# Two more slots for the weight stream of a latent-attention and state-space layer on eight cores

**Trace summary.** The page is one execution under the profiler, slowest core; times in us unless marked ns, Lnnn a source line. Parts: engine busy times, 40 slices in busy tenths (PEclk is TensorE's granted clock), DMA queues, the critical chain, the costliest instruction groups (busy, mean ns, idle before and its releaser), DMA issues.

```text
span 286.7 us, 4788 instructions; the slowest of 8 cores (280.9 to 286.7 us)
## 1 busy us (share of the span) xinstructions
PE 269.8 (94%) x1658; PEld 173.3 (60%) x1658; DVE 157.8 (55%) x254; ACT 84.1 (29%) x139; POOL 122.8 (43%) x145
## 2 busy tenths in 40 slices
PE   7799999999799999999999989999998799999982
PEld 3466666778378487586585769986952343435321
DVE  1678729983206168299869799988421125203003
ACT  2879533035320131410120441203452014300001
POOL 3313787988887982939769791000001000000000
PEclk9999999999999999999999999999999999999998
DMA  4999979879999897995895879407999999999992
GB/s 79 314 328 290 351 256 325 254 190 258 338 295 346 220 341 233 303 325 177 212 382 127 244 265 365 153 2 216 279 375 304 325 337 342 339 344 334 351 343 88
DMA packets 21878, 78.49 MB, mean 274 GB/s; under 512 B 10080, under 2 KB 10080, under 8 KB 14688
## 3 DMA queue, kind: packets, MB, share of 16 engines
q1 hardware_dynamic: 21856, 78.21, 84.6%
HBM read 73.74 MB, written 4.46 MB: 273 GB/s over the span
## 4 chain that ended last, share of the span: by engine, by line
PE 62%; DMA 24%; SPq 7%; DVE 2%; issue 2%; ACT 1%; DVEq 0%; ACTq 0%
PE ps L1221 13%; DMA late<-in_late 11%; PE ps L1183 8%; PE ps L1185 8%; PE ps L1184 8%; DMA more_raw<-in_units 5%; SPq L435 5%; PE ps L1255 5%; DMA w_raw<-in_units 4%; DMA x_cols<-in_x_cols 4%; PE ps L1284 3%; PE ps L1286 3%; PE ps L1285 3%; PE ps L1436 3%; PE ps L1239 2%
## 5 line engine op out<-in xcount | busy, mean ns | idle before, releaser
L1183 PE MATMUL ps<-h_hi,w_hi 128*128 128x512 f32 x128 | 51.6, 403 | 2.3 <-DVE w_lo L868 1.5
L1185 PE MATMUL ps<-h_hi,w_lo 128*128 128x512 f32 x128 | 50.0, 391 | 0.0
L1184 PE MATMUL ps<-h_lo,w_hi 128*128 128x512 f32 x128 | 49.9, 390 | 0.0
L868 DVE TENSOR_TENSOR w_lo<-w_raw,w_hi 128x512 fp32r<-128x512 f32 (+3 forms) x20 | 28.0, 1413 | 31.6 <-ACT w_hi L537 31.2
L1221 PE MATMUL ps<-w_raw,h_own 128*64 128x512 f32 (+1 forms) x192 | 37.1, 526 | 2.0 <-DMA w_raw<-in_units 2.0
L1183 PEld LDWEIGHTS ps<-h_hi,w_hi 128*128 128x128 f32 x128 | 24.0, 188 | 14.4 <-issue 9.9
L808 POOL TENSOR_TENSOR cw<-bbar,powers 128x512 f32<-128x512 f32 x16 | 24.6, 1537 | 18.6 <-PE ps L1239 17.3
L1185 PEld LDWEIGHTS ps<-h_hi,w_lo 128*128 128x128 f32 x128 | 24.0, 188 | 5.2
L1184 PEld LDWEIGHTS ps<-h_lo,w_hi 128*128 128x128 f32 x128 | 24.1, 188 | 4.5
L811 POOL TENSOR_TENSOR cw<-cw,tmp 128x512 f32<-128x512 f32 x16 | 24.9, 1554 | 2.3
L1221 PEld LDWEIGHTS ps<-w_raw,h_own 128*64 128x64 f32 x192 | 12.9, 136 | 19.4 <-issue 17.4
(11 more groups left out here) (208 smaller groups left out, 412.9 us busy)
## 6 DMA issues: line engine op xcount, KB each, us to landing
w_raw<-in_units SPq DMA_DIRECT2D x40, 1024.0 KB, 12.2
more_raw<-in_units SPq DMA_DIRECT2D x11, 1024.0 KB, 27.4
w_whole<-in_units SPq DMA_DIRECT2D x4, 1024.0 KB, 22.9
u_scratch<-ev SPq DMA_DIRECT2D x8, 480.0 KB, 9.2
u<-u_scratch SPq DMA_DIRECT2D x8, 480.0 KB, 10.3
x_cols<-in_x_cols SPq DMA_DIRECT2D x7, 512.0 KB, 12.1
w_raw<-in_first SPq DMA_DIRECT2D x8, 256.0 KB, 9.7
w_raw<-in_units SPq DMA_DIRECT2D x2, 960.0 KB, 9.4
```

The costliest lines, as they stand in the source:

```text
L868: v.tensor_tensor(lo(w)[:, cols], raw(w)[:, cols], hi(w)[:, cols].bitcast(F32), ALU.subtract).then_inc(S.lo_done, 1)
L1183: pe.matmul(o, s_hi, m_hi, start=start, stop=False)
L1184: pe.matmul(o, s_hi, m_lo, start=False, stop=False)
L1185: return pe.matmul(o, s_lo, m_hi, start=False, stop=stop)
```

**Old kernel.**

| what | us |
|---|---|
| time, median of 3 | 290.0 (288.31 to 290.06) |
| profiled execution | 288.55 |
| its span on the slowest core (core 0) | 286.7 |
| spans of the eight cores | 280.9 to 286.7 |
| PE busy | 269.8 (94%) |
| DVE / ACT / POOL busy | 157.8 / 84.1 / 122.8 |
| moved by DMA | 78.49 MB, mean 274 GB/s |

**Reference program.**

```python
D_MODEL, SEQ, DEPTH = 2048, 512, 1       # 8 heads, latents of 512 (query) and 256 (key/value), rope 64
def _layer(x, positions, ...):
    h = _rms_norm(x, g_pre)
    proj = h @ w_in
    c_q, c_kv, k_rope, gate_mla, u_ssm, gate_ssm = split(proj, [512, 768, 832, 1856, 2880])
    mla_out = _mla(c_q, c_kv, k_rope, positions, g_q, w_uq, g_kv, w_ukv)     # causal latent attention
    ssm_out = _s5(u_ssm, ...)       # complex diagonal scan per 16 channels, gelu, then y @ w_glu:
                                    # val * sigmoid(gate)
    mixed = concatenate([mla_out * silu(gate_mla), ssm_out * silu(gate_ssm)])
    return x + _rms_norm(mixed @ w_out, g_post)
```

**Modification.** Two slots, `beside_raw`, are laid over the turned matrices `mats`, `u2` and part of `ev`. They are free once `ckv0` has been used, which is behind the last `chunk_inputs`, and they take only units up to the end of the gate. What lay there and is written in the same time moves: the key latents `lat_kv` to the SBUF of `h_own`, the products and turned values of the key rotation (`k_mul`, `k_rot`) to the SBUF of the state-space outputs. The gate's four units are split in two entries, and the first two are fetched ahead of `ckv2`, no longer behind it. By the rule of `place`, they get the two new slots. TensorE's wait for the gate activation `gs_s`, which frees PSUM bank 3, moves from ahead of the first key chunk to ahead of its first product in bank 3.

```diff
-         ("ckv1", 1), ("uq", 3), ("uk", 1), ("ckv2", 1), ("gate", 4), ("val", 4), ("osa", 4), ("osb0", 1),
+         ("ckv1", 1), ("uq", 3), ("uk", 1), ("ckv2", 1), ("gate0", 2), ("gate1", 2), ("val", 4), ("osa", 4), ("osb0", 1),
...
-         "gm7", "gs0", "u7", "gs1", "gs2", "gs3", "gs4", "gs5", "gs6", "gs7", "ckv0", "ckv1", "uq", "uk", "ckv2",
-         "gate", "val", "osa", "osb0", "osb1", "uv", "osb2", "osb3", "oma", "omb")
+         "gm7", "gs0", "u7", "gs1", "gs2", "gs3", "gs4", "gs5", "gs6", "gs7", "ckv0", "ckv1", "uq", "uk", "gate0",
+         "ckv2", "gate1", "val", "osa", "osb0", "osb1", "uv", "osb2", "osb3", "oma", "omb")
...
-SLOTS = RING + HRING + MORE
+BESIDE = 2
+SLOTS = RING + HRING + MORE + BESIDE
...
-    free.update({s: last("ckv2") for s in range(RING + HRING, SLOTS)})
+    free.update({s: last("ckv2") for s in range(RING + HRING, SLOTS - BESIDE)})
+    free.update({s: last("ckv0") for s in range(SLOTS - BESIDE, SLOTS)})
     loads = [0] * SLOTS
     for w in LOAD:
-        s = min((n for n in free if n < RING or w not in NTH), key=lambda n: (free[n], n))
+        s = min((n for n in free if n < RING or (w not in NTH and (n < SLOTS - BESIDE or w <= last("gate1")))),
+                key=lambda n: (free[n], n))
...
         h_own = sb("h_own", [P, KT, OWN], at_h_own)
+        lat_kv = sb("lat_kv", [P, TT, KVR], at_h_own)
...
         braw = sb("braw", [P, 2, PAIRS, GC], at_mats)
-        lat_kv = sb("lat_kv", [P, TT, KVR], at_mats)
+        beside_raw = sb("beside_raw", [P, BESIDE, UNIT], at_mats)
...
-        k_mul = sb("k_mul", [P, 4, TT, HALF], at_ev)
-        k_rot = sb("k_rot", [P, TT, 2, ROPE], at_ev + 2048)
...
+        k_rot = sb("k_rot", [P, TT, 2, ROPE], at_sall + 8192)
         mix = sb("mix", [P, KT, OWN], at_sall + 12288)
+        k_mul = sb("k_mul", [P, 4, TT, HALF], at_sall + 12288)
...
-            act.wait_ge(S.w_used, last("gate") + 1)
+            act.wait_ge(S.w_used, last("gate1") + 1)
...
                     for t in range(TT):
+                        if k == 0 and t == TT - 1:
+                            pe.wait_ge(S.gs_done, 1)
                         mm = product(k, t)
...
             pe.wait_ge(S.y_sum, 4)
-            pe.wait_ge(S.gs_done, 1)
```

More of the change, by code:

```diff
@@ L402, in raw @@
                 return w_whole[:, n - RING]
-            return more_raw[:, n - RING - HRING]
+            if n < SLOTS - BESIDE:
+                return more_raw[:, n - RING - HRING]
+            return beside_raw[:, n - SLOTS + BESIDE]
         def lo(w):
@@ L1406, in _ @@
             for i in range(4):
-                rows(FIRST["gate"] + i, y_t, 2 * i, 4, 2, i == 0, i == 3)
+                rows(FIRST[f"gate{i // 2}"] + i % 2, y_t, 2 * i, 4, 2, i == 0, i == 3)
             pe.wait_ge(S.y_sum, BATCHES)
@@ L1529, in _units @@
         put(FIRST["val"] + i, tiles(w_glu, slice(0, CH))[:, 2 * i:2 * i + 2])
-        put(FIRST["gate"] + i, tiles(w_glu, slice(CH, 2 * CH))[:, 2 * i:2 * i + 2])
+        put(FIRST[f"gate{i // 2}"] + i % 2, tiles(w_glu, slice(CH, 2 * CH))[:, 2 * i:2 * i + 2])
         for c, (m, s) in enumerate((("oma", FIRST["osa"] + i), ("omb", FIRST[f"osb{i}"]))):
```

**Predicted.** Behind about 183 us TensorE and the weight fetch, side by side, were taken as the bound. Terms 3.4 + 2.0 + 1.0 = 6.4 us, cut to 6.0 as the stream is only 6.1 earlier: 284.0 us, range 281.5 to 287.2.

**After the run.** The kernel now needs 1.1% less time.

| what | before | changed |
|---|---|---|
| time, median of 7 | 288.47 (287.75 to 290.06) | 285.96 (283.51 to 286.70) |
| profiled execution | 288.55 | 285.60 |
| span of the slowest core | 286.7 (core 0) | 283.7 (core 1) |
| spans of the eight cores | 280.9 to 286.7 | 277.3 to 283.7 |
| PE busy | 269.8 (94%) | 271.1 (96%) |

The ratio is 0.9892, 95% interval [0.9862, 0.9922]: 1.1% faster, or 3.1 us between the means (288.87 and 285.74) and 2.5 us between the medians. Forecast were 284.0 us and a saving of 6.0.

What follows compares the result with a forecast made beforehand.

Steps and rivals of the forecast that it cites:

- 6.1 were forecast: Saturated weight fetch: two units moved into the idle stretch, 2.1 MB at 341 GB/s, make the stream 6.1 us earlier.
- The size of the waits: Waits for units, by matmul starts: 3.4 us at gate and value, near 2.0 us for the last two waits.
- The moved wait: Ahead of the key projection: TensorE gets back 1.0 us for the gate activation, hidden behind the first key matmuls.
- The rival of the prediction: Third key chunk lands at 203 us, TensorE loses 2.5 us, stream no earlier: 292.5 us; chance of slower 0.03.

**Why the prediction was right in direction and half as large in effect.**

**The main cause.** Two new slots let two 1 MB units move into a stretch in which the weight fetch was idle for want of a free slot: from 183.5 to 192 us the fetch ran at 109 GB/s before and at 272 after, on the slowest core of each. The stream behind it is earlier: the last weight unit lands 112.7 us behind the start of a core's last gate unit of its own tokens before and 106.0 us after, 6.7 us sooner, where 6.1 were forecast. TensorE's waits for weight units, 1.9 to 4.0 us a core before (more by the starts of the matmuls), are gone on all eight cores. From the start of that gate unit to the end of the output projection the slowest core took 116.0 us before and 110.7 after, all cores 114.7 before and 110.7 after in the mean. It takes the slots and the order both, as two runs on a chip with a lowered clock show: with the slots kept but the gate fetched behind the third key chunk, the fetch ran at 119 GB/s from 183.5 to 192 us, the last unit landed 111.0 us behind that start (105.6 with the slots and the order, on the same chip), and waits for units stayed on four cores, though the time was 1.0004 of before; with the new order but no slots the kernel took 1.022 of the time before.

**The size of the waits: right.** The prediction read the lost time off the starts of the matmuls instead of off the listed waits: 3.4 us in the value projection and 2.0 in the output projection. Together 5.4; measured on the slowest core 5.3 (116.0 - 110.7). The eight gate and value units took 17.5 us before (210.55 to 228.03) and 13.9 after (212.71 to 226.60), 3.6 less; the way from there to the end of the output projection took 52.7 us before and 51.1 after, 1.7 less.

**The moved wait: wrong, 1.0 us forecast, 0.0 measured.** The step that failed took a wait that goes away for time that comes back. TensorE's wait for the gate activation stood ahead of the key projection; behind the first three key products TensorE turns the last batch's matrices, which GpSimd must have made. The changed kernel, core 1, timeline of GpSimd and of PE:

```profile
170.53 1.39 POOL L816 TENSOR_TENSOR tmp<-bbar,powers 128x512 f32<-128x512 f32 x1
172.06 3.00 POOL L818 TENSOR_TENSOR cw<-cw,tmp 128x512 f32<-128x512 f32 x1
```

```profile
175.31 1.07 PE L1246 MATMUL ps<-consts,cw 128*128 128x128 f32 x8 [0.99 <-POOL cw L818]
```

GpSimd ends at 175.06 and TensorE, now there 1 us sooner, waits 0.99 us for it. From the last of a core's own gate matmuls to the first one of the GLU gate it took 44.4 to 44.5 us on all cores before, and the same after. With the wait moved alone, in the kernel before, 1.0 us for the activation became 1.0 us for GpSimd and the time was 1.0025 [0.9997, 1.0052] of before. In the trace of before this could be read, core 0:

```profile
169.86 3.04 POOL L811 TENSOR_TENSOR cw<-cw,tmp 128x512 f32<-128x512 f32 x1
173.15 1.06 PE L1239 MATMUL ps<-consts,cw 128*128 128x128 f32 x8
```

GpSimd's last step ended at 172.90 and the turning began at 173.15, so the two met just there, and the idle time of the one hid the other.

**From there to the time: 2.2 us missed.** In the profiles the slowest core reached its last own gate unit 2.2 us later in the changed kernel than in the kernel before, so of 5.3 us only 3.0 show in the spans (286.7 to 283.7). (Another 1.5 us of the distance between 284.0 and 285.96 goes the other way: the forecast started from 290.0, the median of three runs, and over seven the kernel before took 288.47.) The 2.2 us arise at 79 us, where the change does nothing; the changed kernel, core 1:

```profile
76.00:78.90 2.90, 0.51 (x4) 0.01 (x1) 0.00 (x0) 0.00 (x0) 2.90 (x3) 1.00 0.91 283
78.90:82.40 3.50, 3.48 (x10) 1.17 (x12) 0.00 (x0) 0.00 (x0) 3.21 (x4) 0.51 1.03 257
82.40:86.00 3.60, 3.60 (x42) 3.14 (x39) 0.00 (x0) 0.00 (x0) 3.06 (x6) 1.00 0.95 247
```

TensorE stood 2.4 us for a unit and was then granted 0.51 of its clock, the lower of its levels of 1.2 and 2.4 GHz, for 3.5 us. The matmuls behind that unit began at 82.35 us, and at 80.12 in the kernel before, which waited 2.0 us there and kept its clock. The Trainium skill, TensorE: Matmul & The Clock Gate, Part 1, says that half the clock is the state at rest and activity releases it; the trace agrees, with 0.51 behind the wait. The fall is no work of the change: it came at the same place, for 3.4 us, on a core of the kernel before with the wait moved alone (at 80.0 us) and on one of the kernel before with more in its queue (at 78.0). Over the ten kernels profiled in this study, the slowest core began its last own gate unit between 163.7 and 167.5 us, 164.8 before and 167.0 in the changed kernel.

One unlucky profile does not settle it, though. Over seven executions of each the means differ by 3.1 us (2.3 to 4.0 by the interval), so 5.3 did not show there either. In six of the seven of the changed kernel the slowest core had a mean clock of 0.983 to 0.989; in the seventh no core was below 0.994, and it took 283.51 us, 5.4 less than the mean of the kernel before, 288.87. Of the kernel before the clocks of only one execution on that chip are known (0.995 to 0.999). Whether it was hit less often, and why, stays open.

**The rival of the prediction did not come.** It was that the third key chunk, now fetched behind two gate units, would be late. Its rounding was in time and TensorE waited for it on no core. Without the slots, where that chunk had to wait for a place as well, TensorE stood up to 5.9 us for it.

**What the prediction did not see: the gain hangs on the clock.** On other chips, where TensorE was granted 0.81 of its clock in parts of the time behind 214 us, the changed kernel was no faster: 293.93 us against 293.48 on one, and with the moved wait undone 1.0003 [0.9973, 1.0032] on another. There the kernel before has next to nothing to win back. With its old fetch and only the wait moved it waited 0 to 0.9 us a core for units, and the way from the last matmul of the value projection to the end took TensorE 53.8 to 55.9 us, where it takes 51.6 at full clock without any wait. Two streams run side by side and the later one sets the time; at full clock that was the fetch in the kernel before, at the lowered clock the two are nearly level there, and with the earlier fetch it is TensorE. That the stream is earlier there too shows in the landing of the last unit, 111.4 us behind the start of the last own gate unit with the old fetch and 105.6 with the new one on the same chip. It shows as well in what 2.1 MB more in the queue cost: 1.018 [1.012, 1.024] in the kernel before and 1.008 [1.003, 1.014] in the changed one. That the clock would pay idle time back was tried, and it does so at most in small part: on the four cores with the less lowered clock, pauses of 5.8 us where the waits had been made that way 5.0 us longer. That the clock, and nothing else about those chips, takes the gain is read from these traces; no variant was run at full clock. What also stays open is why some dies were granted less than others, and whether a little of the lowered clock comes from the missing waits: on one chip the way from the last matmul of the value projection to the end was 53.8 to 55.9 us with the old fetch and 53.9 to 57.5 us with the new one, with no unit waited for in either.

**What to carry to other kernels.**

Where a fetch idles for want of a slot and is saturated later, a slot that comes free earlier is worth its transfer time, but no more than the waits of the engine that uses the data; read these off the starts of its instructions, which showed 5.4 us where the list showed 4.0. Before a removed wait is counted, look for what the engine needs next and when that is ready: here another engine's step ended 0.25 us before it was needed. And ask how the balance of two parallel streams looks at another granted clock: a gain of 1.1% on a chip at full clock was none on two at 0.81 in part of the time.

**What the runs showed of the hardware.**

- In a program with matmuls on all cores the granted clock fell to 0.81 on three chips, in bursts of 3 to 15 us. Most of them lay behind 214 us, some on cores 6 and 7 between 65 and 95 us and near 200 us. When the kernel before and the changed one were first profiled, no core had any. The Trainium skill, TensorE: Matmul & The Clock Gate, Part 1, has this level, 13/16, as a limit on peak current that takes a whole die once three of its cores run dense matmuls, and that holds while the load lasts. The traces agree with the level (0.81). Those first two traces, at 1.00 with eight cores at work, show that it does not always come, and the bursts that it does not hold while the work lasts.
- The bursts came nearly alike on two neighbouring cores and differed between the pairs of a die. So these traces do not show the page's whole die: in the changed kernel, timed once more, the clock was 0.81 for 5.1 us from 242 us on cores 2 and 3 and 1.00 then on cores 0 and 1, of the same die.
- A TensorE idle for 2.4 us was granted 0.51 for the next 3.5 us on one core of the changed kernel, so that eight matmuls took 3.62 us in place of 1.94. After a wait of 2.0 us at the same place, in the kernel before, eight matmuls took 1.94 us. After waits of 6.0 to 7.7 us, with 2.1 MB more in the queue of the kernel before, the clock was 0.50 for 6.8 us.
